# Two cast copies of the down projection's weights, issued in the mixing stage instead of the attention stage

## The edit

The two copies that fill fdb, each of 11 of the 22 row blocks of w_ff_down, leave `copies(4)`, which GpSimd runs in the fifth attention iteration. They are issued by GpSimd in `pool_mix`: the first after product n = 5 (chunk 0), the second after n = 18 (chunk 2, the third one). Nothing else differs; SyncE still waits for both before it loads Wdn.

```diff
@@ copies(it)
             for kk in {1: (0, 1, 2), 2: (3, 4, 5, 6), 3: (7, 8, 9, 10)}.get(it, ()):
                 e.dma_start(out=ffb[kk], in_=w_ff_d[kk]).then_inc(d_cf, 16)
-            if it == 4:
-                e.dma_start(out=fdb[:, 0:11, :], in_=w_fd_d[:, 0:11, :]).then_inc(d_cd, 16)
-                e.dma_start(out=fdb[:, 11:22, :], in_=w_fd_d[:, 11:22, :]).then_inc(d_cd, 16)
@@ pool_mix(e)
                 if n == 2:
                     load_x_rows(e, 0)
                     load_x_rows(e, 1)
+                if n == 5:
+                    e.dma_start(out=fdb[:, 0:11, :], in_=w_fd_d[:, 0:11, :]).then_inc(d_cd, 16)
+                if n == 18:
+                    e.dma_start(out=fdb[:, 11:22, :], in_=w_fd_d[:, 11:22, :]).then_inc(d_cd, 16)
                 if n == 28:
                     load_x_rows(e, 10)
                     load_x_rows(e, 11)
```

## The program it belongs to

```python
proj = x @ w_in                      # q, k, v (3 groups x 8 heads x 64), u (512), gate logits (2 x 1024)
attn = merged dilated attention of rope(q), rope(k), v       # three (window, dilation) groups
y_attn = attn @ w_attn_br
glu = gelu(s5_ssm(u)) @ w_glu
y_ssm = (glu[..., :512] * sigmoid(glu[..., 512:])) @ w_ssm_br
gates = sigmoid(gate_logits + b_gate)
mixed = gates[0] * y_attn + gates[1] * y_ssm
h = layer_norm(ALPHA * x + mixed @ w_out)
ff = (silu(h @ w_ff_gate) * (h @ w_ff_up)) @ w_ff_down       # 2816 hidden
out = layer_norm(ALPHA * h + ff)
```

## Baseline

| what | value |
|---|---|
| time, median of 3 runs | 1266.87 us (1265.21 to 1267.38) |
| the profiled execution's time | 1264.71 us |
| its span | 1262.8 us |
| spans of the eight cores | 1254.3 to 1262.8 us |
| mean granted TensorE clock of the slowest core | 0.961 |
| PE, DVE, ACT, POOL busy | 92%, 55%, 31%, 25% |
| DMA moved | 183.48 MB |

### One profiled run, no edit

How to read it: one execution, slowest core, us unless ns; L and a number is a source line. 1 busy time by engine, 2 the same in 40 slices (tenths; PEclk the granted TensorE clock), 3 DMA queues, 4 the chain that set the end, 5 groups by cost and what they waited for, 6 DMA issues and landing times.

```text
span 1262.8 us, 20699 instructions; the slowest of 8 cores (1254.3 to 1262.8 us)
## 1 busy us (share of the span) xinstructions
PE 1161.1 (92%) x7496; PEld 601.2 (48%) x7496; DVE 695.0 (55%) x980; ACT 389.1 (31%) x516; POOL 318.5 (25%) x337
## 2 busy tenths in 40 slices
PE   4799889898999954799999999999999999999997
PEld 3564364555575543444444444444444444444443
DVE  5797957687867579732254645472521352153125
ACT  4562343344432243532215153332021111101110
POOL 4203644355554332122215253330000000000000
PEclk9899999998999955899999999999999999999999
DMA  9936989996768962797225328675264136216102
GB/s 160 174 120 153 123 162 122 130 158 79 99 87 118 133 226 70 210 220 243 101 100 201 132 95 300 222 247 188 84 250 151 49 137 228 103 67 233 35 17 84
DMA packets 49442, 183.48 MB, mean 145 GB/s; under 512 B 5728, under 2 KB 20832, under 8 KB 39904
## 3 DMA queue, kind: packets, MB, share of 16 engines
q0 software_dynamic: 12544, 58.23, 28.7%
q1 hardware_dynamic: 36224, 120.78, 28.3%
q10 hardware_dynamic: 576, 3.15, 0.7%
HBM read 192.68 MB, written 57.66 MB: 198 GB/s over the span
## 4 chain that ended last, share of the span: by engine, by line
PE 80%; DVE 8%; issue 5%; DMA 3%; ACT 3%; POOL 0%; DVEq 0%; ACTq 0%; POOLq 0%; SPq 0%
PE ps L1121 24%; PE ps L1142 12%; PE ps L823 9%; PE ps L1046 9%; PE ps L874 7%; PE ps L1088 4%; PE ps L841 3%; PE ps L929 2%; PE ps L1056 2%; PE ps L1061 2%; DVE BM L415 2%; PE ps L860 2%; PE ps L1031 2%; DMA xin<-x 1%; DMA WB<-w_qkv 1%
## 5 line engine op out<-in xcount | busy, mean ns | idle before, releaser
L1121 PE MATMUL ps<-xT,WF 128*128 128x512 bf16 x1408 | 304.7, 379 | 0.0
L1121 PEld LDWEIGHTS ps<-xT,WF 128*128 128x128 bf16 x1408 | 137.7, 98 | 165.6
L823 PE MATMUL ps<-xT,WB 128*128 128x512 bf16 x768 | 180.7, 382 | 10.3 <-DVE RC L350 5.0
L744 DVE TENSOR_TENSOR AT<-ps,SG 128x512 bf16<-128x512 f32 x88 | 60.9, 692 | 209.1 <-PE ps L1121 204.2
L1142 PE MATMUL ps<-Wdn,AT 128*128 128x512 bf16 x704 | 152.6, 379 | 0.0
L1446 POOL TENSOR_SCALAR_AFFINE_SELECT PB<-PB 128x512 bf16<-128x512 bf16 x150 | 102.2, 701 | 122.1 <-ACT PB L1186 122.1
L1186 ACT ACTIVATE PB<-ps 128x1024 bf16<-128x1024 f32 (+1 forms) x96 | 80.2, 835 | 136.6 <-PE ps L841 135.3
L1346 ACT ACTIVATE SG<-ps 128x512 f32<-128x512 f32 x88 | 52.6, 598 | 225.5 <-PE ps L1121 221.9
L1046 PE MATMUL ps<-xT,WG 128*128 128x512 bf16 x512 | 115.7, 379 | 0.0
L823 PEld LDWEIGHTS ps<-xT,WB 128*128 128x128 bf16 x768 | 70.8, 98 | 91.5 <-issue 19.8
L1142 PEld LDWEIGHTS ps<-Wdn,AT 128*128 128x128 bf16 x704 | 68.8, 98 | 83.1 <-issue 0.2
(11 more groups left out here) (158 smaller groups left out, 1353.6 us busy)
## 6 DMA issues: line engine op xcount, KB each, us to landing
WF<-ffb SPq DMA_DIRECT2D x44, 1024.0 KB, 8.1
WG<-gtb SPq DMA_DIRECT2D x24, 512.0 KB, 3.5
ffb<-w_ff POOLq DMA_DIRECT2D x11, 1024.0 KB, 43.5
hscr<-HT POOLq DMA_DIRECT2D x16, 512.0 KB, 5.1
XJ<-hscr SPq DMA_DIRECT2D x16, 512.0 KB, 4.2
WB<-w_qkv POOLq DMA_DIRECT2D x5, 1536.0 KB, 14.8
out<-PRE SPq DMA_DIRECT2D x15, 512.0 KB, 2.7
XJ<-x POOLq DMA_DIRECT2D x14, 512.0 KB, 3.5
```

Of the source, the lines that this page charges most:

```text
L744: e.tensor_tensor(out=AT[:, f, :], in0=PS[1 + 2 * (f % 2)], in1=SG[:], op=ALU.mult).then_inc(v_at, 1)
L823: ins = e.matmul(PS[bank], lhsT=WB[it % 2][:, kt, off:off + 128], rhs=xT[:, kt, tc * 512:(tc + 1) * 512], start=(kt == 0), stop=(kt == NKT ...
L1121: ins = e.matmul(PS[2 * (f % 2) + which], lhsT=WF[kk % NWS][:, kt, which, (f % 2) * 128:(f % 2) * 128 + 128], rhs=xT[:, kt, qt * 512:(qt + ...
```

## Expected

The prediction took TensorE to set the time in both places the change touches. It summed +7.5 us (second copy's stall) and -1 us (attention stage) to +6.5, rounded down, and predicted 1273 us, range 1265 to 1281.

## Timing with the edit

New time over old: 1.0261, so slower.

The changed kernel took 1300.28 us (median of 4 runs) against 1267.12 us for the kernel before on the same chip: ratio 1.0261, 95% interval 1.0238 to 1.0284, slower by about 33 us. The forecast was 1273 us with a range up to 1281 us.

A forecast was written before the change was run, and what follows sets the result against it.

The forecast's parts named there:

- The direction: Whole kernel: slower by over 0.2% at chance 0.70, within 0.2% at 0.17, faster by over 0.2% at 0.13.
- The small gain forecast where the copies left: Attention stage, 400 to 440 us: taking the copies away returns 0 to 3 us of TensorE idle time, taken as 1.
- the gate weights loaded beside it have some 25 us of slack, so it costs nothing: First copy, issued about 580 us and through by about 615 us: gate weight loads beside it have slack, cost nothing.
- the mechanism: Chunk 2: HT stores queue behind the second copy on GpSimd; row 4's residual, overwriting that HT buffer, waits and stalls TensorE.
- 7.5 us for the store: Second copy: first HT store lands near 710 us, its buffer is wanted at about 702.5 us; TensorE stalls 7.5 us.
- 0 to 3 us for the x rows behind it: Second copy: x rows behind the HT stores in GpSimd's queue may add 0 to 3 us to the stall.
- The mis-sized term: Second copy: issued at 677.5 us, ends near 708 us; first HT store lands near 710 us if the queue works in order.
- My 28 us for the copy: Second copy: about 28 us from 56.2 us for both before, plus 3 us for other queues' traffic.
- The range: Whole kernel time: 1265 to 1281 us around the predicted 1273 us.

## Looking back

### Why the forecast of 1273 us was wrong, and what was right in it

The kernel became 33 us slower (1300.28 us), and the cause is the DMA traffic of the two copies in their new places. The long packets of the first held up the reloads of gate weights, and TensorE waited 17.3 us for them at the start of chunk 1. The second kept the stores of HT behind it in GpSimd's queue, and TensorE waited 15.3 us for residuals in the output projection of chunk 1. With the first copy alone moved the kernel took 1286.16 us (+19), with the second alone 1282.06 us (+15).

- **The direction was right.** The small gain forecast where the copies left (1 us of 0 to 3) is neither shown nor refuted. TensorE, idle for 2.7 us between 420 and 440 us before, was full there after. GpSimd's first sum of the mixing stage came 3.4 us earlier on the slowest core and 1.5 us earlier in the mean of the eight (549.7 to 548.2 us), which is within the spread of the cores (541.4 to 551.7 us).
- **The step that failed: "the gate weights loaded beside it have some 25 us of slack, so it costs nothing".** This term of the first copy was put at nothing and measured 19.5 us. The slack was about right (37.8 - 17.3 = 20.5 us), the delay was never estimated. A reload of 0.5 MB landed 37.8 us after issue, where reloads in that stretch before took 11.9 us in the median. The stretch cost 19.5 us, of which 17.3 us is the wait and some 2 us the products after it at a lower granted clock (16 in 5.62 us instead of 3.45 us). In the trace the two queues get about as many packets, on two cores exactly 112 each in 24 us, as if they took turns by packet. The copy's packets hold 22.5 KB and take 3.2 us, the reloads' hold 3.6 KB and take 0.25 us, so SyncE's queue moved only 0.56 MB in 24 us. With the same bytes in packets of 2 KB (the rows of fdb padded) it moved 3.31 MB in the same stretch, and this stall was gone on all eight cores. The Trainium skill, "DMA: Bandwidth & Descriptors", section "Queues, rings and completion order", states that each DMA engine goes round robin between queues at the granularity of a packet; the runs agree. Three cores were nearly spared (waits of 3.0 to 6.7 us) where their first reload had gone out 7.2 to 8.1 us before the copy; on the other five it was 3.6 to 6.1 us, and they waited 16.6 to 18.1 us.
- **The second copy: the mechanism was right, the size was not.** The queue does work in order: on all eight cores the first HT store landed 2.4 to 3.6 us after the copy, whenever that was (for instance copy at 729.2 us, store at 732.8 us). I had summed 7.5 us for the store and 0 to 3 us for the x rows behind it. Measured, the first residual of the projection came 13.5 us later than before (17.34 against 3.87 us from GpSimd's last sum of the chunk to the issue of the x row that this residual releases) and the rest of it ran 3.7 us longer (14.29 against 10.55 us between the first and the last x row's issue), with the first x row taking 8.3 us to land: 17.2 us. The mis-sized term is the time from the copy's issue to the store's landing: 32.5 us in my sum (677.5 to 710), 39.2 us measured (693.6 to 732.8). My 28 us for the copy halved the 56.2 us in which both had landed before. But they overlapped: the first landed 33.4 us after its issue and the second 23.4 us behind it, so a copy that starts alone had taken 33.4 us there too. Here it took 35.6 us, and the store 3.6 us more instead of 2.
- **That freeing the stores alone would cure the second stall was my error in an experiment.** With short packets and the stores issued by ScalarE the kernel took 1282.50 us, no better, because the x row behind the copy took over the wait (16.1 us of TensorE's on the slowest core). With the x rows moved as well it took 1277.95 us.
- **The range** (1265 to 1281 us) ended below the time with either copy moved alone (1286.16 and 1282.06 us), so it had room for neither stall as it was.

### What to carry to other kernels

Before a copy goes beside latency-critical loads, ask three things of it: how long one of its packets is (a contiguous row of 22.5 KB blocks each turn for 3 us; padding the destination's rows cut it to 2 KB and gave the other queue six times the bytes), what else stands in the same queue behind it until it lands, and whether a load has slack against the whole copy rather than against its fair share. A place where nothing urgent is in flight, as in the attention stage here (DMA engines 96% busy with the copies, TensorE busy for 37.3 of 40 us), is better than one that only looks half empty in the mean.

### What was not expected of the hardware

The same copy of 11 row blocks landed in 34.5 and 35.6 us on cores 0 and 1, where it was issued at the same time (693.3 and 693.6 us, each from its own start), and in 20.7 to 22.7 us on cores 3, 5 and 7, whose neighbours 2, 4 and 6 issued theirs 17 to 20 us later. Cores 2, 4 and 6 took 26.5 to 28.7 us, though by these times their copies overlapped the neighbour's by about 5 us at most. So a copy is slowest where both cores of a pair copy at once, but the neighbour's copy is not all of it: nearly alone it took anything from 20.7 to 28.7 us. The second stall followed: 15.3 us of TensorE's wait on core 1, 5.1 to 6.2 us on cores 2, 4 and 6, 1.1 us on core 5. That it is the pair's memory and not something else is argued, not shown. The Trainium skill, "HBM Reference", section "Specifications (TRN2)", says that the two cores of a pair share one domain's bandwidth; the slow pair 0 and 1 agrees, the spread among the other six cores is left open, and no run here put one core of a pair alone on purpose.

Packets of 2 KB cost the first copy some 10 us of its own time (44.0 us against 34.3 us) and the second little (40.2 us against 38.4 us with the second moved alone in long packets), and left the time until the first HT store landed on the slowest core as long as in that kernel (33.3 against 33.4 us).
